# One stage for the second merge and the routing, half of the merge's gates moved into the recurrence's last round, and router scores with the tokens as the moving operand

**Profile.** The page is one execution under the profiler, slowest core; times in us unless marked ns, Lnnn a source line. Parts: engine busy times, 40 slices in busy tenths (PEclk is TensorE's granted clock), DMA queues, the critical chain, the costliest instruction groups (busy, mean ns, idle before and its releaser), DMA issues. The chain is left out here.

```text
span 2584.8 us, 56033 instructions
## 1 busy us (share of the span) xinstructions
PE 2392.9 (93%) x23947; PEld 2121.0 (82%) x23947; DVE 1258.7 (49%) x1645; ACT 1021.3 (40%) x1446; POOL 400.2 (15%) x272
## 2 busy tenths in 40 slices
PE   4999989999999999999958997993999999999995
PEld 3888778889999999999947886882888888888884
DVE  4123310005458458447462112346677676676775
ACT  4222221112333333333323111322667666676674
POOL 2231131111111111111103110003112112111110
PEclk7999999999999999999979998995999999999998
DMA  3112231111101101101005233723787878878875
GB/s 122 33 39 82 100 110 53 60 54 35 36 26 45 44 18 45 44 18 45 28 2 162 86 97 121 253 106 145 266 304 276 318 280 293 300 283 312 301 277 222
DMA packets 186126, 351.48 MB, mean 136 GB/s; under 512 B 10848, under 2 KB 113248, under 8 KB 185984
## 3 DMA queue, kind: packets, MB, share of 16 engines
q1 hardware_dynamic: 179648, 327.78, 35.4%
q0 software_dynamic: 6336, 21.63, 3.1%
HBM read 302.20 MB, written 47.19 MB: 135 GB/s over the span
## 5 line engine op out<-in xcount | busy, mean ns | idle before, releaser
L1836 DVE TENSOR_TENSOR ex_w_lo<-ex_raw,ex_w_hi 128x1024 fp32r<-128x1024 f32 x256 | 306.3, 1224 | 136.1 <-ACT ex_w_hi L1828 133.1
L1828 ACT ACTIVATE ex_w_hi<-ex_raw 128x1024 fp32r<-128x1024 f32 x256 | 266.2, 1059 | 59.1 <-PE ex_out L2094 57.9
L198 PE MATMUL hg_proj<-trunk_h_hi,hg_w_hi 128*128 128x320 f32 x768 | 244.8, 319 | 0.0
L200 PE MATMUL hg_proj<-trunk_h_hi,hg_w_lo 128*128 128x320 f32 x768 | 238.0, 310 | 3.2 <-issue 3.2
L199 PE MATMUL hg_proj<-trunk_h_lo,hg_w_hi 128*128 128x320 f32 x768 | 238.0, 310 | 1.0 <-issue 1.0
L2092 PE MATMUL ex_out<-ex_w_hi,ex_x_hi 128*128 128x512 f32 x512 | 205.6, 402 | 2.2 <-DVE ex_x_lo L1854 2.2
L2093 PE MATMUL ex_out<-ex_w_hi,ex_x_lo 128*128 128x512 f32 x512 | 200.5, 392 | 0.0
L2094 PE MATMUL ex_out<-ex_w_lo,ex_x_hi 128*128 128x512 f32 x512 | 200.2, 391 | 0.0
L198 PE MATMUL hg_proj<-trunk_h_hi,trunk_w_hi 128*128 128x320 f32 x512 | 162.2, 317 | 4.6 <-ACTq L220 4.6
L1828 ACT ACTIVATE ex_w_hi<-all_raw 128x1024 fp32r<-128x1024 f32 x128 | 133.1, 1056 | 79.2 <-PE ex_out L2094 66.8
L199 PE MATMUL hg_proj<-trunk_h_lo,trunk_w_hi 128*128 128x320 f32 x512 | 159.1, 311 | 0.0
(11 more groups left out here) (341 smaller groups left out, 5727.6 us busy)
## 6 DMA issues: line engine op xcount, KB each, us to landing
all_raw<-in_w_exp_gate_dram SPq DMA_DIRECT2D x32, 2048.0 KB, 11.3
ex_raw<-in_w_exp_up_dram SPq DMA_DIRECT2D x32, 2048.0 KB, 10.4
ex_raw<-in_w_exp_down_dram SPq DMA_DIRECT2D x32, 2048.0 KB, 17.2
trunk_w_raw<-in_w_in_dram SPq DMA_DIRECT2D x48, 512.0 KB, 4.2
hg_w_raw<-in_w_in_dram SPq DMA_DIRECT2D x16, 512.0 KB, 4.7
ya<-gm_ya SPq DMA_DIRECT2D x8, 640.0 KB, 3.4
m_a<-ma_m SPq DMA_DIRECT2D x8, 640.0 KB, 3.5
yb<-hg_Kt_b SPq DMA_DIRECT2D x8, 640.0 KB, 5.1
```

What stands on the lines that cost most here:

```text
L198: nc.tensor.matmul(out, self.hi[s][:, k, :], x_hi[:, k, c], start=(k == 0), stop=False)
L200: mm = nc.tensor.matmul(out, self.lo[s][:, k, :], x_hi[:, k, c], start=False, stop=(k == KC - 1))
L1828: nc.scalar.activation(w_hi[u % RING][:], src, ACT.Copy).then_inc(s["w_hi_ready"], 1)
L1836: ops.tensor_tensor(w_lo[u % RING][:], src, w_hi[u % RING][:].bitcast(F32), ALU.subtract).then_inc(s["w_lo_ready"], 1)
```

**Starting point.**

- median of 3 runs: 2586.32 us
- the profiled execution: 2586.57 us
- its span: 2584.8 us
- TensorE (PE) busy: 2392.9 us (93%)
- VectorE (DVE) busy: 1258.7 us (49%)
- ScalarE (ACT) busy: 1021.3 us (40%)
- GpSimd (POOL) busy: 400.2 us (15%)
- mean granted clock of PE: 0.963 of full speed
- PE busy, 1240 to 1300 us: 59.45 of 60 us
- PE busy, 1300 to 1360 us: 25.82 of 60 us, clock 0.50 to 0.83
- PE busy, 1400 to 1590 us: 190 of 190 us, clock 1.00
- PE busy, 1590 to 1610 us: 4.62 of 20 us, clock 0.77 and 0.50

**Reference program.**

```python
def trunk(x, ...):                                  # 256 prompt tokens and 1024 sample tokens, D = 1024
    h = rmsnorm(x, norm1_g)
    u, v, q, i, z_f, z_b, g_o, g_a, g_b = split_cols(h @ w_in)          # each 1024 wide
    ya = gmlp_branch(gelu(u), gelu(v), ...)
    yb = hgrn2_branch(q, i, z_f, z_b, ..., g_o)     # 8 heads, a gated linear recurrence both ways
    m = sigmoid(g_a) * (ya @ w_branch_a) + sigmoid(g_b) * (yb @ w_branch_b)
    x = x + m @ w_out
    x = x + expert_choice_ffn(rmsnorm(x, norm2_g), w_router, ...)
    return rmsnorm(x, final_g)

def expert_choice_ffn(x, w_r, ...):                 # 16 experts, each picks its top C = 2*T/16 tokens
    aff = softmax(x @ w_r)
    gate, idx = top_k(aff.T, C)
    ...                                             # the experts: gather, SwiGLU, scatter
```

**Patch.** In the last round of the recurrence, four of the eight gate tiles of the second merge are projected behind the output gate's; their sigmoids go into buffers of the recurrence that are free by then, and to DRAM. The second merge and the routing become one stage, `mix_route`: four gate tiles, then eight branch tiles, then the token tiles. The merged rows stay in SBUF and are not stored and loaded. The first half of yb is split early, the second half after the gates, piece by piece, into the memory of h; w_out is split into the memory of h and yb. Router scores: before, the transposed tokens were the stationary operand and the 16 columns of the router the moving one, in 8 products; now the router's columns, padded to 32, are stationary in four column groups and the 128 tokens move, and one more product with a 0/1 matrix (`pick`) adds the four partial sums and turns them back. The transposes stand one block earlier.

```diff
+        W.last_round, W.last_slots = HEADS, {3: (1, 2), 4: (0, 4)}
...
+        sg = (q, vT, K_odd, K_rest)
...
+        tiles_last = [(HEADS - 1, TGO)] + [(HEADS, t) for t in range(GATES)]
...
+        def act_gate_buffers(act, t):
+            if t == 0:
+                act.wait_ge(s["gla_step"], gla_at(HEADS - 1, DIAG))
+                act.wait_ge(s["Q_ready"], NQ * (HEADS - 1) + 2 + 2 * NQ)
+            elif t == 1:
+                act.wait_ge(s["v_step"], HEADS + CREDIT)
+                act.wait_ge(s["silu_ready"], HEADS + CREDIT)
+            elif t == 2:
+                act.wait_ge(s["gla_step"], gla_at(HEADS - 1, LEVELS))
+                act.wait_ge(s["K_ready"], LEVELS * HEADS + 2 * LEVELS)
+            else:
+                act.wait_ge(s["gla_step"], gla_at(HEADS - 1, KTB))
+        def act_gate(act, t, part):
+            out, free = W.result(act, HEADS, t, part)
+            nc.scalar.activation(sg[t][:, part * PART:(part + 1) * PART], out, ACT.Sigmoid).then_inc(free, 1)
...
-                W.load(sp, HEADS, 0, next_tile)
+                W.load(sp, HEADS, 0, next_tiles[0])
+                W.load(sp, HEADS, 1, next_tiles[1])
                 store(sp, HEADS - 2)
+                for t in range(2, GATES + 1):
+                    W.load(sp, HEADS, t, next_tiles[t])
+                for t in range(GATES - 1):
+                    store_gate(sp, t)
                 store(sp, HEADS - 1)
+                store_gate(sp, GATES - 1)
                 sp.wait_ge(s["y_stored"], 16 * (HEADS + CREDIT))
+                sp.wait_ge(s["sg_stored"], 16 * GATES)
...
-def residual_route(nc, C, x_prompt, x_sample, w_out, m_dram, norm2_g, w_router, x3, h2, w_first):
+def mix_route(nc, C, w_in, w_branch, w_out, y_dram, sg_dram, m_in, x_prompt, x_sample, norm2_g, w_router, x3, h2, w_first, h_hi, h_lo):
...
+        def y_hi(k):
+            return ya_hi[:, k, :] if k < KEPT else h_hi[:, k - KEPT, :]
+        def y_lo(k):
+            return ya_lo[:, k, :] if k < KEPT else h_hi[:, k, :]
+        def o_hi(k):
+            return piece(own_lo, k * D, D) if k < EARLY else piece(late_hi, (k - EARLY) * D, D)
+        def o_lo(k):
+            if k < EARLY:
+                return piece(own_lo, (EARLY + k) * D, D)
+            return piece(late_hi, (KC - EARLY + k - EARLY) * D, D) if k < KC - 1 else piece(late_lo, 0, D)
+        y_raw = [m[:, 2, :], m[:, 3, :], staging[:, 0:T], staging[:, T:2 * T]]
+        o_raw = [staging[:, i * D:(i + 1) * D] for i in range(3)]
...
-        def sp_m(sp, i):
-            if i >= MR:
-                sp.wait_ge(s["m_lo_ready"], i - MR + 1)
-            t = ORDER[i]
-            sp.dma_start(m_raw[i % MR][:], m_dram.rearrange("(k p) t -> p k t", p=P)[:, :, t * P:(t + 1) * P]).then_inc(m_loaded[i % MR], 16)
...
+        def act_y_late(act, part, k):
+            if part == 0:
+                act.wait_ge(s["group_done"], ALL_GATES)
+                act.wait_ge(y_loaded[k % KEPT], 32)
+            c = WIDE[part]
+            nc.scalar.activation(y_hi(k)[:, c], y_raw[k % KEPT][:, c], ACT.Copy).then_inc(s["y_late_hi"], 1)
+        def dve_y_late(dve, part, k):
+            dve.wait_ge(s["y_late_hi"], KEPT * part + k - KEPT + 1)
+            c = WIDE[part]
+            nc.vector.tensor_tensor(y_lo(k)[:, c], y_raw[k % KEPT][:, c], y_hi(k)[:, c].bitcast(F32), ALU.subtract).then_inc(s["y_late_lo"], 1)
...
+        def dve_mix(dve, r, part):
+            q, c = PARTS3 * r + part, WIDE[part]
+            g = ALL_GATES + q
+            dve.wait_ge(s["group_done"], g + 1)
+            if part == 0:
+                if r < HG_GATES:
+                    dve.wait_ge(s["sg_loaded"], 16 * (2 if r < 2 else HG_GATES))
+                else:
+                    dve.wait_ge(s["gate_moved"], PARTS3 * (r - HG_GATES + 1))
+                dve.wait_ge(prev_loaded[r % 2], 16 * (r // 2 + 1))
+            nc.vector.tensor_tensor(m[:, r, c], proj[g % 4][:, 0:c.stop - c.start], m[:, r, c], ALU.mult).then_inc(s["branch_moved"], 1)
+            dve.wait_ge(s["branch_moved"], q + 1)
+            nc.vector.tensor_tensor(m[:, r, c], m[:, r, c], m_prev[:, r % 2, c], ALU.add).then_inc(s["added"], 1)
...
+        def act_w(act, k):
+            if k == 0:
+                act.wait_ge(s["group_done"], ALL_GATES)
+            if k == EARLY:
+                act.wait_ge(s["group_done"], ALL_GROUPS)
+            act.wait_ge(w_loaded[k % 3], 16 * (k // 3 + 1))
+            nc.scalar.activation(o_hi(k), o_raw[k % 3], ACT.Copy).then_inc(s["w_hi_ready"], 1)
...
+        def tokens(i):
+            t = ORDER[i]
+            return m[:, :, t * P:(t + 1) * P]
+        def mixed(eng, i):
+            end = (ORDER[i] + 1) * P
+            part = next(n for n, c in enumerate(WIDE) if end <= c.stop)
+            eng.wait_ge(s["added"], PARTS3 * (KC - 1) + part + 1)
         def act_m(act, i):
             if i >= NT:
                 return
             if i >= 2:
                 act.wait_ge(s["wo_done"], i - 1)
-            act.wait_ge(m_loaded[i % MR], 16 * (i // MR + 1))
-            nc.scalar.activation(m_hi[i % 2][:], m_raw[i % MR][:], ACT.Copy).then_inc(s["m_hi_ready"], 1)
+            else:
+                act.wait_ge(s["group_done"], PARTS3 * (TILES - 1 + i))
+            mixed(act, i)
+            nc.scalar.activation(m_hi[i % 2][:], tokens(i), ACT.Copy).then_inc(s["m_hi_ready"], 1)
         def dve_m(dve, i):
             if i >= NT:
                 return
             dve.wait_ge(s["m_hi_ready"], i + 1)
-            nc.vector.tensor_tensor(m_lo[i % 2][:], m_raw[i % MR][:], m_hi[i % 2][:].bitcast(F32), ALU.subtract).then_inc(s["m_lo_ready"], 1)
+            nc.vector.tensor_tensor(m_lo[i % 2][:], tokens(i), m_hi[i % 2][:].bitcast(F32), ALU.subtract).then_inc(s["m_lo_ready"], 1)
...
+        def pe_tile(pe, n):
+            if n:
+                pe.wait_ge(s["t_lo_ready"], n)
+            for part, c in enumerate(WIDE):
+                g = PARTS3 * n + part
+                if g >= 4:
+                    old = g - 4
+                    pe.wait_ge(s["gate_moved"] if old < ALL_GATES else s["branch_moved"], old + 1 - (old >= ALL_GATES) * ALL_GATES)
+                out = proj[g % 4][:, 0:c.stop - c.start]
+                for k in range(KC):
+                    if n == GATES and part == 0 and k == 0:
+                        pe.wait_ge(s["y_lo_ready"], KEPT)
+                    if n == GATES and k >= KEPT:
+                        pe.wait_ge(s["y_late_lo"], KEPT * part + k - KEPT + 1)
+                    hi, lo = (h_hi[:, k, c], h_lo[:, k, c]) if n < GATES else (y_hi(k)[:, c], y_lo(k)[:, c])
+                    nc.tensor.matmul(out, w_hi[n % 2][:, k, :], hi, start=(k == 0), stop=False)
+                    nc.tensor.matmul(out, w_hi[n % 2][:, k, :], lo, start=False, stop=False)
+                    mm = nc.tensor.matmul(out, w_lo[n % 2][:, k, :], hi, start=False, stop=(k == KC - 1))
+                mm.then_inc(s["group_done"], 1)
...
-        def pe_logits(pe, i):
+        def pe_quads(pe, i):
             pe.wait_ge(s["hT_ready"], i + 1)
+            if i == 0:
+                pe.wait_ge(s["loaded"], 32)
+            else:
+                pe.wait_ge(s["partial_ready"], i)
             if i >= NS:
                 pe.wait_ge(s["shifted_ready"], 1)
             for k in range(KC):
-                mm = nc.tensor.matmul(logits[:, i, :], hT[i % 2][:, k, :], wr[:, k, :], start=(k == 0), stop=(k == KC - 1))
-            mm.then_inc(s["logits_ready"], 1)
+                j = k % 4
+                mm = nc.tensor.matmul(quads[j * TILE:(j + 1) * TILE, :], wr[:, k, :], hT[i % 2][:, k, :], start=(k < 4), stop=(k >= 4))
+            mm.then_inc(s["quads_ready"], 1)
+        def pe_logits(pe, i):
+            pe.wait_ge(s["partial_ready"], i + 1)
+            if i == 0:
+                pe.wait_ge(s["pick_ready"], 1)
+            nc.tensor.matmul(logits[:, i, :], partial[:], pick[:], start=True, stop=True).then_inc(s["logits_ready"], 1)
...
+        def act_partial(act, i):
+            act.wait_ge(s["quads_ready"], i + 1)
+            if i:
+                act.wait_ge(s["logits_ready"], i)
+            nc.scalar.activation(partial[:], quads, ACT.Copy).then_inc(s["partial_ready"], 1)
...
-                act_m(act, 0)
-                for j in range(KC // 2):
-                    act_w(act, j)
+                act_tile(act, 1)
+                for n in range(GATES):
+                    if n == 0:
+                        act_y(act, 0)
+                        act_y(act, 1)
+                    for part in range(PARTS3):
+                        act_gate(act, n, part)
+                        if n == 0 and part < 2:
+                            act_y(act, 2 + part)
+                    act_tile(act, n + 2)
+                for part in range(PARTS3):
+                    for k in range(KEPT, KC):
+                        act_y_late(act, part, k)
+                for r in range(KC):
+                    if r < EARLY:
```

(109 more changed lines are left out.)

177 lines of the change are left out of this document (131 added, 46 removed).

**Estimate beforehand.** TensorE was taken to set the time where the change acts, except at three idle places. About 66 us from last round, merge, border and first token tile, plus 8 us from scores, became some 72 us: 2515 us, between 2500 and 2536.

**Effect.** New time over old: 0.9745, so faster.

The changed kernel takes 2519.99 us (median of 4 runs, 2518.41 to 2521.02) against 2585.49 us before (median of 4, 2584.52 to 2587.89). The ratio is 0.9745, with a 95% interval of 0.9728 to 0.9762: 65.5 us or 2.5% faster. The profiled executions have spans of 2584.8 and 2516.6 us, 68.2 us apart.

A forecast was written before the change was run, and what follows sets the result against it.

The forecast's parts named there:

- The last round as long as a full one: Recurrence's last round: would take the full period of 96 us instead of 87, last reciprocal near 1354, next stage near 1380.
- 20 us paid for 54 us saved: Half the gates leave the second merge, saving 54 us; the next stage starts 20 us later.
- The merge at 166 us: Second merge: twelve tiles of about 13.6 us with splits made early take 166 us, ending near 1547 instead of 1592.
- The border of 15.4 us to the routing gone: Border from merge to routing: 15.4 us vanish, since merged rows are in SBUF and w_out is split during branch tiles.
- 6 us in the first token tile: First token tile of the routing: some 6 us of slow clock and waits go with the border.
- 8 us by the scores: Router scores: 1.7 us a token tile about halves, a small product adds a little; 8 us over eight tiles.
- The top-k and the experts unchanged: Behind the scores: top-k is unchanged; exposed top-k and experts start earlier by the whole sum, some 72 us.
- The strongest way to the other side: Token tiles: 5 us TensorE stall in each of ten, late splits another 25, ending near 2590 us; slower had chance 0.03.

**Why the prediction was right.**

The main cause of the 65.5 us is that two stretches in which TensorE stood idle or ran at half its clock are gone: the last round of the recurrence, with the border behind it, was filled with gate tiles that had to be done anyway, and the border ahead of the token tiles was closed, as w_out is prepared during the branch tiles and the merged rows stay in SBUF. Half of the gain, 33 us, is the four gate tiles in the recurrence's last round: with all eight gates put back into the merge and nothing else undone, the kernel took 2552.89 us instead of 2519.99. The joined stage with its early splits and rows in SBUF brings 27.7 us alone, and the new form of the scores 7.5 us: with the old form put back the kernel took 2527.48 us. Measured one by one they add up to 68 by the medians, against 65.5 for the whole, and to 67.1 by the traces, against 67.8.

Point by point:

- **The last round as long as a full one.** The forecast took the 96 us from one reciprocal to the next in full rounds, said that the last reciprocal would start at 1354 and the next stage at 1380, and booked 20 us paid for 54 us saved. The trace has 1353.1 and 1380.3. That is 21.5 us paid when both traces are counted from the recurrence's first reciprocal, 22 against the run with the gates put back, and the four tiles saved are 55 us. TensorE was busy for 25.8 of the 60 us between 1300 and 1360 before, and is for 59.45 now. The 8.15 us reciprocal, two products of 1.5 us and the store of the last head now run beside matmuls and not alone.
- **The merge at 166 us.** It took 169.0. The tile was taken as 13.6 us, from distances between starts of 0.22 us, with which the formula gives 13.44; at the 0.227 us of the trace it is 24 x (2 x 0.227 + 0.12) = 13.8, which makes 165 us for twelve. Of the other 4 us, 1.6 are a slow clock at the start and 1.7 the one wait for the late half of yb. This is the largest term that was mis-sized: the second merge gave back 63 us of its 232, and not 66. Four gate tiles are 55 of these 63; the other 8 are three waits inside the old merge (2.5, 4.0 and 1.2 us) and a slow clock behind the longest of them, against the one wait of 1.7 now. The forecast put the waits and the slow clock of the old merge at 14 us; at 13.8 us a tile they were nearer to 12. That the early splits are what removed them is read from what ended the waits, and no run shows it alone.
- **The border of 15.4 us to the routing gone.** It is gone, to within 0.1 us. The reason given was twofold, rows in SBUF and w_out split early, and both were needed: with w_out late the kernel took 2531.98 us (12 us slower), with the rows through DRAM 2535.44 (13.4 by the ratios), with both 2539.16 (17.1). Either one alone would have left most of the border in place, since the two preparations ran beside each other. Both together bring back 17.1 us (16.4 by the traces) of the 20.4 that the border and the first token tile gave up; what brings back the other 3 to 4 us was not tested.
- **6 us in the first token tile.** It was 5.0: the tile took 10.95 us instead of 15.91.
- **8 us by the scores.** The two traces have 6.2 us over seven tiles, and with the old form put back the kernel was 7.5 us slower (7.0 by the ratios, 5.4 by the traces up to the experts). "About half" of 1.7 us was the guess for the eight products; they take 0.58 us and the extra product 0.14, which is 0.98 us less, but some 0.2 us are lost at the starts around the two (the next two matmuls take 0.58 us from start to start and not 0.45), and 0.78 us a tile are left.
- **The top-k and the experts unchanged.** The softmax starts 69.2 us earlier and the experts 68.8: 0.4 us was given back. The strongest way to the other side was some 5 us of stall in each token tile and 25 us for late splits, and it did not come: a token tile is 12.84 us against 13.62, without a wait in the usual ones, and the late split of yb cost one wait of 1.7 us.

The Trainium skill, in "TensorEngine Tiling (Array Packing)", section "Performance Considerations", lists for a small moving side just this: swap the operands and tile by columns, fourfold at 32 columns; its section "Theoretical Speedup" puts that at up to four times. An estimate by that figure is 0.43 us for the eight products that took 1.70. The trace has 0.58, a factor of 2.9, and over the whole token tile the swap is worth 0.78 us and not 1.27: 0.15 us in the eight products, 0.14 for the added one and 0.2 at the starts around them make the difference.

The forecast was 2515 us and the time 2520. The terms as forecast (20 paid; 66, 15.4, 6 and 8 saved) add up to 75 us, and the forecast took 71 without a reason for the step down; with the whole sum it would have been 2511 us, 9 us off and not 5, so some of its closeness is luck. The terms that were off, 3 us in the merge, 1 us in the first tile, 2 us in the scores and 1.5 us in the last round, bring the 75 to the 68 us that the traces show at the softmax, counted from the first reciprocal. The rest of the way to the medians' 65.5 us is between the executions: the traced one of the changed kernel is the fastest of its four, 1.6 us below the median, and that of the kernel before is 1.1 us above its own.

**What to carry to other kernels.**

Where one stage ends in a serial tail of another engine, look for work of the next stage that depends on nothing of this one and has a place to put its results: here four gate tiles of 55 us cost some 22 us in a round that was half empty. About half of that price, 9 us, was known ahead by one subtraction, the period of a full round less that of the last; the other half is the matmuls that still run when the recurrence's last steps are done. A border between two stages has as many causes as there are things to prepare; take away one of two that run side by side and most of the border stays. Price a long run of matmuls by a distance over many starts: 0.007 us too little in one is 4 us in the 576 matmuls of 512 columns of twelve tiles. Compare two traces from an event ahead of the change: here that event alone moved by up to 3 us between kernels with the same code ahead of it.

**What the runs showed of the hardware that was not expected.**

The granted clock fell after a break of only 4.0 us. In the profiled execution of the changed kernel it fell late: the first four matmuls behind the break ran at full pace or near it, and the slow ones followed them.

```profile
1380.63 0.39 PE L1607 MATMUL mx_logit_bank<-trunk_h_lo,trunk_w_hi 128*128 128x512 f32 x1
...
1381.68 0.63 PE L1608 MATMUL mx_logit_bank<-trunk_h_hi,trunk_w_lo 128*128 128x512 f32 x1
1382.11 0.63 PE L1606 MATMUL mx_logit_bank<-trunk_h_hi,trunk_w_hi 128*128 128x512 f32 x1
...
1384.24 0.63 PE L1608 MATMUL mx_logit_bank<-trunk_h_hi,trunk_w_lo 128*128 128x512 f32 x1
...
1385.89 0.39 PE L1608 MATMUL mx_logit_bank<-trunk_h_hi,trunk_w_lo 128*128 128x512 f32 x1
```

The two stretches beside it give the two levels, 0.50 of full speed (1.2 GHz) and 1.00 (2.4 GHz):

```profile
1382.00:1384.00 2.00, 2.00 (x6) 1.52 (x6) 0.00 (x0) 0.00 (x0) 0.00 (x0) 0.50 1.01 315
...
1386.00:1388.00 2.00, 2.00 (x11) 1.64 (x10) 0.18 (x1) 1.27 (x1) 1.89 (x1) 1.00 1.00 415
```

From start to start a matmul of 512 columns takes 0.43 us at the lower level and 0.227 at the upper; some eight matmuls ran at the lower one, which cost 1.6 us. Four other variants have the same break of 4.0 us, and in each of them already the first matmul behind it was slow, as here with w_out prepared late:

```profile
1379.72 0.77 PE L1605 MATMUL mx_logit_bank<-trunk_h_hi,trunk_w_hi 128*128 128x512 f32 x1 [4.00 <-PEq L118]
1380.28 0.63 PE L1606 MATMUL mx_logit_bank<-trunk_h_lo,trunk_w_hi 128*128 128x512 f32 x1
```

Some seven matmuls were slow in three of the four and some eleven in the fourth, the one with the rows through DRAM. So when the clock falls, and for how long, differs between executions behind one and the same break. Behind the break of 16 us at the same border before, eight matmuls ran at the lower level too; with the rows through DRAM the first token tile took 13.6 us behind a break of 10.4 us and not 10.95, 2.6 us more. So a break of 4 us cost nearly as much in clock as one of 16. Behind the shorter waits of 1.69 us here and 2.47 us in the merge before, the granted clock stayed at 1.00.

The Trainium skill, in "TensorE: Matmul & The Clock Gate", section "Wait — 56ns, not 53.3ns?", gives 426.7 ns cold and 215.7 ns warm for 512 columns, from start to start of back-to-back matmuls; the trace agrees with the first (0.43 us) and is 11 ns above the second (0.227 us), in a stream in which nearly every matmul has a weight load of its own.

At full clock the distances are 0.227 us for 512 columns, 0.147 for 320 and 0.120 for 256. All three are columns / 2.4 GHz plus 13 to 14 ns, so in these products of split operands the cut into pieces matters less than one might think: 1280 tokens cost nearly the same in four pieces of 320 as in pieces of 512, 512 and 256 (4 x 0.147 = 0.588 us against 0.574).
